# Tables of a fused decoder step: query weights in a ring, two stage buffers, four one-hot buffers, eight banks early, and tile 5 asked in the mixer

### Which function is being tuned?

```
q  = (x @ wq).reshape(T, 8, 256)                    # 1024 x 2048 query weights
s1 = einsum('thd,hnd->thn', q[..., :128], keys1); s2 likewise with keys2
v1, i1 = top_k(s1, 16); v2, i2 = top_k(s2, 16)
sc, ci = top_k(v1[:, :, :, None] + v2[:, :, None, :], 16)
expert = e1 * 128 + e2; gate = softmax(sc)
act = gelu(einsum('td,thkd->thk', x, u_tab[expert]))
y   = einsum('thk,thkd->td', gate * act, v_tab[expert])
h = h + y;  h = h + (p @ ple_in) * sigmoid(rmsnorm(h) @ ple_gate);  rmsnorm(h)
```

### Which lines change?

Query weights no longer lie in SBUF as a whole in the expert half (`wq_sb`, 64 KB of each partition). A ring of two quarters replaces them, read from the relaid copy: SP loads the first two, and ACT loads a further one behind each `act_queries`. The room holds a second `weight_stage` and four instead of two one-hot buffers for each side; `w_chunks` gets a third buffer. Until the dense pass begins, small products go round all eight banks. Tile 5 is asked in mixer tile 8 instead of in steps 0 to 13 of the line, its choices begin at step 0, and rows of tiles 6 to 8 are loaded 6 to 10 steps ahead (`C_LOAD_AT`). The first 96 groups stand in 9 steps instead of 14, the dense passes in steps 10 to 59 and 61 to 104 instead of 15 to 56 and 58 to 98, and the gates after the fourth begin three steps apart.

```diff
-ASK = {1: 0, 2: 1, 3: 2, 4: 3, 6: 4}
+ASK = {1: 0, 2: 1, 3: 2, 4: 3, 6: 4, 8: 5}
...
+LATER = EARLY + 2
-for _i in range(5, ALLT):
+for _i in range(LATER, ALLT):
-        Q_AT[(_i - 5) * 16 + 3 * _b + (1 if _b == 0 and _i == 5 else 0)] = (_i, _b)
-C_AT = {(i - 5) * 16: i for i in range(5, ALLT)}
+        Q_AT[(_i - 5) * 16 + 3 * _b] = (_i, _b)
+C_AT = {(i - 5) * 16: i for i in range(LATER, ALLT)}
+C_LOAD_AT = {10: 6, 22: 7, 38: 8}
-            TOP_AT[(_i - 5) * 16 + 3 + 3 * _b + _x] = (_i, _b, _x)
+            TOP_AT[(_i - 5) * 16 + (3 if _i > 5 else 0) + 3 * _b + _x] = (_i, _b, _x)
-W_STEPS = ((96, 0, 14), (32, 17, 29), (32, 33, 45), (32, 49, 57))
-V_STEPS = ((15, 57), (58, 99))
+W_STEPS = ((96, 0, 9), (32, 17, 29), (32, 33, 45), (32, 49, 57))
+V_STEPS = ((10, 60), (61, 105))
-ADD_AT = {57: 0, 99: 1}
+ADD_AT = {60: 0, 105: 1}
-BEGIN = (63, 68, 73, 96, 100, 104, 108, 113, TAIL)
+BEGIN = (63, 68, 73, 97, 106, 109, 112, 115, TAIL)
...
-            wq = sb("wq_sb", [P, KD, PH * 2 * P])
-            ab = sb("slot_onehots", [P, 2, 2, 4, P])
-            wc = sb("w_chunks", [P, 2, GROUP * P, EB])
+            late = sb("late_sb", [P, 16 * D])
+            wc = sb("w_chunks", [P, 3, GROUP * P, EB])
+            wq = late[:, 0:8 * D].rearrange("p (q s k n) -> p q s k n", q=2, s=2, k=KD)
+            ab = late[:, 8 * D:12 * D].rearrange("p (g f q t) -> p g f q t", g=4, f=2, q=4)
+            stages = (stage[:, :, :, :], late[:, 12 * D:16 * D].rearrange("p (k t r) -> p k t r", k=CHUNKS, t=PIECE))
...
+            def small_bank(n):
+                return bank[n % 8] if n < JOBS_B else bank[6 + n % 2]
+            def wq_load(eng, n):
+                b = n % 4
+                for k in range(2):
+                    eng.dma_start(wq[:, n % 2, k, :, :].rearrange("p k n -> p (k n)"), relaid[RELAID["pq", 2 * b + k]]).then_inc(wq_in[n % 2], 16)
...
-                for b in range(4):
-                    sp.dma_start(wq[:, :, b * 512:(b + 1) * 512],
+                for b in range(2):
+                    wq_load(sp, b)
...
                     if t == LATE_AT:
                         sp.wait_ge(s["sm_ps"], JOBS["q", ALLT - 1, 3] + 1)
+                        sp.wait_ge(s["sm_ps"], JOBS["G", W_GROUPS - 1] + 1)
+                        all_spilled(len(DENSE))
...
-                    pe.wait_ge(s["sm_sb"], n - 1)
-                    return bank[6 + n % 2]
+                    pe.wait_ge(s["sm_sb"], n - 7 if n < JOBS_B else n - 1)
+                    return small_bank(n)
...
+                    if n == 0:
+                        pe.wait_ge(s["sm_sb"], JOBS_B)
...
+                def queries(i, b):
+                    act_queries(act, i, b, small)
+                    n = quarter(i, b) + 2
+                    if n < 4 * (ALLT - LATER):
+                        wq_load(act, n)
...
-                    if g >= 2:
-                        act.wait_ge(s["sm_ps"], JOBS["G", g - 2] + 1)
+                    if g >= 4:
+                        act.wait_ge(s["sm_ps"], JOBS["G", g - 4] + 1)
...
-                    if at == 0 and n > 0:
-                        act.wait_ge(s["spilled"], 16 * n)
+                    if at == 0 and n >= 2:
+                        act.wait_ge(spilled[n % 2], 16 * (n // 2))
```

More of the change, by code:

```diff
@@ L212 @@
 for _t in range(END):
+    if _t == V_STEPS[0][0]:
+        JOBS_B = len(JOBS)
     if _t in C_AT:
@@ L2035, in small @@
                 def small(*name):
-                    return bank[6 + JOBS[name] % 2]
+                    return small_bank(JOBS[name])
                 def in_psum(*name):
@@ L2153, in _ @@
                         if ask and n == 0:
-                            act_queries(act, *ask, small)
+                            queries(*ask)
                         if ask and n == 1:
```

69 lines of the change are left out of this document (36 added, 33 removed).

### Where does the old version spend its time?

One profiled execution on the slowest core, in us unless ns is written; L12 is line 12 of the kernel. 1 busy time (PEld: TensorE's weight loads), 2 busy tenths in 40 slices (PEclk: granted clock), 3 DMA queues, 4 the chain that ended last, 5 costly groups with the idle time before them and its releaser, 6 DMA issues.

```text
span 4646.2 us, 45492 instructions
## 1 busy us (share of the span) xinstructions
PE 3376.1 (73%) x15950; PEld 2731.4 (59%) x15950; DVE 3093.6 (67%) x6931; ACT 964.5 (21%) x2157; POOL 1819.5 (39%) x1503
## 2 busy tenths in 40 slices
PE   2657977686866766653564999999987999889634
PEld 1547877676765665543453776776765556556311
DVE  0334477979798689883788677577677444763586
ACT  0102212020202020202665232231330000000111
POOL 4000003333335544462333545445435444663374
PEclk8668988797977887766665999999998999999866
DMA  9233337676667876685667899799789777998496
GB/s 299 73 112 111 140 136 276 218 267 213 262 216 290 301 280 240 250 300 202 222 235 248 299 344 361 288 335 390 280 318 377 292 293 292 396 398 319 179 340 224
DMA packets 433951, 1233.08 MB, mean 265 GB/s; under 512 B 61591, under 2 KB 178871, under 8 KB 410154
## 3 DMA queue, kind: packets, MB, share of 16 engines
q0 software_dynamic: 209232, 762.41, 44.9%
q1 hardware_dynamic: 212986, 417.33, 25.2%
q10 hardware_dynamic: 11504, 50.43, 2.7%
HBM read 1168.95 MB, written 86.15 MB: 270 GB/s over the span
## 4 chain that ended last, share of the span: by engine, by line
PE 30%; DMA 13%; DVE 4%; ACT 3%; POOL 2%; issue 1%; ACTq 1%; SPq 1%; DVEq 0%
PE pbank L1963 22%; DMA v_blocks<-in_peer_v_dram 9%; PE pbank L1933 3%; PE pbank L1950 2%; DMA spread_weights<-weight_stage 2%; POOL expert_rows L329 2%; PE pbank L1990 2%; ACT slot_onehots L2071 1%; DVE wq_sb L2213 1%; DMA expert_rows<-in_peer_v_dram,slot_data 1%; DMA c_three<-h_after_mixer 1%; ACT slot_onehots L2073 1%; DVE expert_rows L391 1%; ACTq L2072 1%; DVE slot_onehots L2225 1%
## 5 line engine op out<-in xcount | busy, mean ns | idle before, releaser
L329 POOL DMA_INDIRECT expert_rows<-in_peer_u_dram,slot_data x1088 | 1389.8, 1277 | 2465.5 <-DVE slot_data L391 1601.3
L391 DVE CUSTOM_DVE_ANT_0 expert_rows<-expert_rows,c_three 128x1024 f32<-128x1024 f32 x1088 | 1292.9, 1222 | 285.0 <-DMA expert_rows<-in_peer_u_dram,slot_data 272.8
L1963 PE MATMUL pbank<-v_blocks,w_chunks 128*128 128x512 f32 x3072 | 1387.2, 609 | 129.1 <-DMA v_blocks<-in_peer_v_dram 98.4
L1963 PEld LDWEIGHTS pbank<-v_blocks,w_chunks 128*128 128x128 f32 x3072 | 940.2, 310 | 515.7 <-issue 124.7
L329 POOL DMA_INDIRECT expert_rows<-in_peer_v_dram,slot_data x320 | 377.4, 1179 | 284.6 <-DVE wq_sb L2213 210.9
L2213 DVE SCALAR_TENSOR_TENSOR wq_sb<-expert_rows,slot_data,wq_sb 128x1024 f32<-128x1024 f32 x320 | 411.0, 1284 | 114.9 <-DMA expert_rows<-in_peer_v_dram,slot_data 101.5
L1950 PE MATMUL pbank<-slot_onehots 128*128 128x128 f32 x1536 | 274.3, 338 | 155.2 <-ACT slot_onehots L2073 106.0
L2225 DVE TENSOR_SCALAR slot_onehots<-iota,slot_rows 128x128 f32<-128x128 f32 x768 | 219.1, 368 | 231.7 <-PE pbank L1950 153.8
L1950 PEld LDWEIGHTS pbank<-slot_onehots 128*128 128x128 f32 x1536 | 251.5, 244 | 206.1 <-issue 183.4
L1072 PE MATMUL mbank<-att_sc,att_pT 128*128 128x128 f32 (+1 forms) x672 | 134.4, 383 | 237.4 <-DVE att_sc L1666 213.9
L1072 PEld LDWEIGHTS mbank<-att_sc,att_pT 128*128 128x128 f32 (+1 forms) x672 | 124.8, 288 | 244.4 <-issue 218.8
(11 more groups left out here) (380 smaller groups left out, 4191.3 us busy)
## 6 DMA issues: line engine op xcount, KB each, us to landing
w_ring<-relaid_weights SPq DMA_DIRECT2D x160, 1024.0 KB, 7.0
v_blocks<-in_peer_v_dram SPq DMA_DIRECT2D x256, 512.0 KB, 8.5
spread_weights<-weight_stage ACTq DMA_DIRECT2D x24, 2048.0 KB
w_chunks<-spread_weights SPq DMA_DIRECT2D x64, 768.0 KB, 17.7
expert_rows<-in_peer_u_dram,slot_data POOLq DMA_INDIRECT x1088, 7.6
w_ring<-in_w_in_dram SPq DMA_DIRECT2D x9, 1024.0 KB, 12.0
relaid_weights<-in_w_in_dram POOLq DMA_DIRECT2D x9, 1024.0 KB, 11.6
relaid_weights<-in_peer_wq_dram POOLq DMA_DIRECT2D x8, 1024.0 KB, 21.7
```

Of the source, the lines that this page charges most:

```text
L329: nc.gpsimd.indirect_dma_start(rows[:, n % RING, :], None, u_tab if kind == "u" else v_tab, bass.IndirectOffsetOnAxis(ap=idx[:, at:at + 1] ...
L391: nc.vector.tensor_tensor_reduce(out=rows[:, n % RING, :], in0=rows[:, n % RING, :], in1=c[:, i % 3, :], scale=1.0, scalar=0.0, op0=ALU.mu ...
L1963: m = t_.matmul(bank[2 * i + b][:, :], wc[:, k % 2, i * P:(i + 1) * P, r], vb[:, n % 4, b * 512:(b + 1) * 512], start=(e == 0), stop=(e == ...
```

### How fast was the old version?

| what | value |
|---|---|
| median of three runs | 4664.73 us (4661.21 to 4666.44) |
| profiled execution, time and span | 4647.94 us, 4646.2 us |
| busy: PE, DVE, POOL, ACT | 3376.1, 3093.6, 1819.5, 964.5 us |
| bytes moved | 1233 MB, 265 GB/s over the span |

### What was predicted before the run?

The prediction took no single engine as the bound: the run is a sum of mixer, spreading, first pass, joint, second pass and remaining steps. New stage times ended at 4484 us, 162 below the span; on the median 4503, range 4430 to 4605.

### What happened to the run time?

Change in run time: -3.6%.

The changed kernel takes 4492.11 us, the median of 4 runs (4486.65 to 4501.61), against 4663.75 for the kernel before (4661.21 to 4666.44, 4 runs): a ratio of 0.9636, 95% interval 0.9616 to 0.9655, or 172 us less. Forecast were 4503, in 4430 to 4605.

What follows compares the result with a forecast made beforehand.

Steps and rivals of the forecast that it cites:

- Mixer tile 8, +21: Mixer's tile 8: asking tile 5 there adds 21 us, between 18 and 35, shown by DVE's longer wait for PE.
- Start at 2170: Start of the expert half: without tile 5 there, spreading starts at 2170 us instead of 2183, 4 us after the transposes.
- Spreading, 272, first block at 2452: Spreading of the groups: 272 us instead of 362, with ACT's copies as floor; first weight chunk lands at 2452.
- First pass, 930: First dense pass: 930 us instead of 918, between 880 and 1008, PE's floor plus dearer blocks under fuller transfers.
- the 25.1 us for normed rows mostly go, since rows are loaded earlier: First dense pass: PE's 25.1 us of waits for normed rows mostly vanish through earlier loads, leaving PE's floor at 880.
- The fuller transfers, +50: First dense pass: a block under full transfers costs 1.0 us more, counted for four blocks in ten, 880 to 930.
- DVE has slack: First dense pass: DVE, 648 busy of 902 us, takes some 80 more for eight steps' rows and will run ahead.
- Joint, 28: Between the dense passes: 28 us instead of 41, between 10 and 45; the late loads still cost 27.9.
- Second pass, 845, and the rest, 229: Second dense pass: 845 us instead of 849; what follows: 229 instead of 312, with 14 steps left instead of 20.
- transfers bound the first pass: Rival for the first dense pass: every block pays 6.2 us, +78, run ends at 4581; chance 0.19.
- Lockstep: Rival for the spreading: only the landing's 55.8 us go, spreading takes 306, +34, run ends at 4537; chance 0.11.
- The slower case: Rival from first block to last row: transfers stay at 326 GB/s on average, 4690 us on the median; chance 0.05.

Runs made afterwards that it cites:

- start_groups: Changed kernel, but in step 0 DVE makes its first groups ahead of its first three rows; 4491.42 us, 0.9618 of the kernel before.
- one_stage: Changed kernel, but ACT waits for the landing of the stage before, as with one stage buffer; 4562.84 us, 0.9771 of the kernel before.
- two_onehots: Changed kernel, but one-hot buffers go round by two again instead of four; 4571.84 us, 0.9787 of the kernel before.
- norm_early: Changed kernel, but rows of tiles 6, 7 and 8 are normed three steps before PE transposes them; 4467.61 us, 0.9581 of the kernel before.
- old_tables: Changed kernel with the old step tables, keeping ring, buffers, banks and tile 5's move; 4570.12 us, 0.9798 of the kernel before.
- ring_once: Changed kernel without the ten later loads of query-weight quarters, so other experts are chosen; 4487.56 us, 0.9620 of the kernel before.
- t5_line: Changed kernel, but tile 5 is asked in the line again, steps 0 to 14; 4508.46 us, 0.9646 of the kernel before.
- rows_first: Changed kernel, but residual rows are asked ahead of the late loads, sum at end of step 59; 4501.04 us, 0.9661 of the kernel before.

### Why was the prediction right?

The span came out at 4485.2 with 4484 forecast. The stages and what was to move in them are right; that the sum meets the span within 1 us is luck, since errors of both signs cancel. The first block came 3 us earlier than forecast, the second pass started 15 later and ended 7 later, and the rest was 6 shorter. On the median the forecast is 11 us too high: it carried over the 16.8 by which the profiled execution before lies under its median, and this one lies 5 under. By its own steps:

1. *Mixer tile 8, +21.* DVE's wait is 18.52 where "near 28" was named, and the mixer hands its last rows to DRAM at 2153.1 instead of 2127.0, +26. Six of these come ahead of tile 8: from the store behind tile 7 to that behind tile 8 it is 195.1 us against 174.9, +20, as forecast. Only 10 of the 20 are in the wait at that line; 6 come behind it, where the fourth quarter and the scores had been priced at nothing.
2. *Start at 2170.* The transposes did come at 2167.8 and ACT's first one-hots at 2169.3, but the first spread matmul at 2182.4, where 2173 was named (some 12 before 2185). The step took the transposes to be what the start waits for and left out that DVE puts three rows ahead of its first group. It cost little: 4 us by start_groups.
3. *Spreading, 272, first block at 2452.* Measured 2448.6. The landing's price was right (62 us by one_stage, forecast 56), tile 5's too. That "the buffers should take half" of the waits for PE was too low: by two_onehots they take 34 us, and of the 16.4 that are left 11.2 are the late start's. So one error made up for the other. ACT was named as the floor, with 234 us for 96 copies, and that held: from its first copy (2184.5) to its last (2427.8) are 243 us. DVE came as near, with 229 busy where 217 were counted.
4. *First pass, 930.* Measured 940, by two wrong terms that cancel. That "the 25.1 us for normed rows mostly go, since rows are loaded earlier" failed: 27.1 stayed, because what PE waits for is DVE's norm in the fifth place of its steps 16 and 32, not the load; norm_early shows it to be worth 30 us with what hangs on it. The fuller transfers, +50, were too dear: without that wait the pass is 910, 30 above the floor of 880, and ten quarters of query weights cost some 9. That "DVE has slack" failed as well: its 742 us of work, 124 of waits for gathered rows and 50 for the slots' rows fill 916 of the 939. How much of the pass these gathers cost is not shown apart from PE's waits for blocks, 27.3 us. And the four one-hot buffers, given nothing here, keep off 32 (two_onehots).
5. *Joint, 28.* Measured 36.6 within ends of 10 and 45, and the cause is the one named, the late loads ahead on SP's queue. Its size was taken from a wait for a block; the chain shows some 20 us of SP's issue, the residual's landing of 12.35 and 4 of DVE's sum.
6. *Second pass, 845, and the rest, 229.* Measured 837 and 223 (4485.2 less 4262). The moved steps are worth what was said: by old_tables the rest is 88 us longer, with 83 forecast.

Of the rivals, *transfers bound the first pass* falls with ring_once and norm_early: fewer bytes hardly shorten it, and one wait less lets the same bytes go at 385 GB/s. The limit of 358 GB/s that the prediction gave from the Trainium skill's "DMA: Bandwidth & Descriptors", section Specifications, is therefore no limit for this kernel's one core. The Trainium skill's "HBM Reference", section Specifications (TRN2), says that a core streaming alone goes well above its share, to some 425 GB/s; the 385 over 910 us agrees with that. *Lockstep* falls with two_onehots. The slower case rested on transfers staying at 326 GB/s; from 2449 to 4262 they ran at 372, 385 and 337.

The prices of the parts do not add up to the gain. By the medians one_stage is 71 us slower than the changed kernel, two_onehots 80, old_tables 78 and t5_line 16, together 245, while all parts at once gave 172. Each price holds beside the other parts only. What the third chunk buffer, the earlier loads of rows and the gates' new places gain alone no run shows.

### What carries over to other kernels?

When two engines pace each other, a wait of one can cost its full length though the other looks busier (62 us of ACT's in one_stage). Where PE waits for DVE, look at DVE's own order of work, and not only at the load in front of it (norm_early). Loads moved along one queue keep their price: ask what stands behind them on that queue before moving them. And price a full DMA by a run with some bytes left out: here 21 MB at a share of 0.98 cost some 9 us.

### What did the runs show of the hardware that was not expected?

An issue on SP is not always short. Three blocks of 512 KB took 1.48 us to issue at the start of the expert half, 20.94 us behind 14 late loads in the changed kernel, and 16.13 in rows_first. SP itself stands still, and whatever comes next in its program, the residual rows in the changed kernel, is asked that much later. The trace names no wait of SP for another engine in these times but 0.7 us of the 20.94. Why the issue takes so long is not shown; each time 14 loads, some 7 MB, had just been issued on the same queue.

A DMA share near 1 was no sure sign of a limit. The first pass ran at 0.98 and 372 GB/s in the changed kernel and at 1.01 and 385 GB/s once PE's wait for normed rows was gone.
